# Separate semaphores for the residual tiles, and another order of the modulation transfers, at the start of a mixture-of-experts stage

### What does this kernel compute?

```python
def modulate(x, g, shift, scale):
    return rmsnorm(x, g) * (1 + scale) + shift

def finish_layer(x, o_nsa, o_dn, g1, sh2, sc2, g2, lp):
    x = x + g1 * (jnp.concatenate([o_nsa, o_dn], axis=-1) @ lp['w_out'])
    return x + g2 * hier_moe(modulate(x, lp['norm_ffn_g'], sh2, sc2), lp)
```

### What does the change do?

The residual rows get one semaphore for each tile in place of a common one. The prompt's modulation is asked for ahead of the residual rows, and the samples' modulation behind them, with a semaphore of its own. VectorE waits for the prompt's modulation, then inside the loop for the tile's own residual row, and ahead of tile 4 for the samples' modulation.

```diff
--- before.py
+++ after.py
@@ -2111,7 +2111,8 @@
 
     PS = m.PS
     XR = 3
-    x_in, mod_in, rw_in, rw_ok, split_ok, h_out = sem("r_x_in"), sem("r_mod_in"), sem("r_rw_in"), sem("r_rw_ok"), sem("r_split_ok"), sem("r_h_out")
+    x_in = [sem(f"r_x_in{i}") for i in range(TILES)]
+    mod_in, mods_in, rw_in, rw_ok, split_ok, h_out = sem("r_mod_in"), sem("r_mods_in"), sem("r_rw_in"), sem("r_rw_ok"), sem("r_split_ok"), sem("r_h_out")
     y_ps, x2_ok, sq_ok, rt_ok, h_ok, hT_ps, hT_ok, lg_ps = [sem("r_" + x) for x in ("y_ps", "x2_ok", "sq_ok", "rt_ok", "h_ok", "hT_ps", "hT_ok", "lg_ps")]
     chain, pch, exp_in, exp_ok, cnt_ok, cnt_ps, rank_ps = [sem("r_" + x) for x in ("chain", "pch", "exp_in", "exp_ok", "cnt_ok", "cnt_ps", "rank_ps")]
     lg_ok, ovf_ok, base_ps, put_ok, ids_ps, ids_ok, te_ok, choice_ok = [sem("r_" + x) for x in ("lg_ok", "ovf_ok", "base_ps", "put_ok", "ids_ps", "ids_ok", "te_ok", "choice_ok")]
@@ -2188,10 +2189,13 @@
                 sp.dma_start(wu, t["expert_w_up"][0, e].rearrange("(p k) n -> p k n", k=KD)).then_inc(done, 16)
                 sp.dma_start(wd, t["expert_w_down"][0, e].rearrange("(p c) n -> p c n", c=DC)).then_inc(done, 16)
 
+            sp.dma_start(mod[:, 0].rearrange("p a d -> p (a d)"), m.mod_dram.ap()[0, 2 * D:5 * D].partition_broadcast(P)).then_inc(mod_in, 16)
             for i in range(PT):
-                sp.dma_start(m.x2[:, i, :], t["x_prompt"][0, i * P:(i + 1) * P, :]).then_inc(x_in, 16)
-            sp.dma_start(m.x2[0:NB * TS, PT, :], t["x_sample"].rearrange("b j d -> (b j) d")).then_inc(x_in, 16)
-            spread_rows(sp, m, mod, 2, 3, mod_in)
+                sp.dma_start(m.x2[:, i, :], t["x_prompt"][0, i * P:(i + 1) * P, :]).then_inc(x_in[i], 16)
+            sp.dma_start(m.x2[0:NB * TS, PT, :], t["x_sample"].rearrange("b j d -> (b j) d")).then_inc(x_in[PT], 16)
+            for b in range(NB):
+                sp.dma_start(mod[b * TS:(b + 1) * TS, 1].rearrange("p a d -> p (a d)"),
+                             m.mod_dram.ap()[1 + b, 2 * D:5 * D].partition_broadcast(TS)).then_inc(mods_in, 16)
             for n in range(3):
                 load_base(n)
             sp.wait_ge(y_ps, TILES)
@@ -2528,9 +2532,11 @@
             V.tensor_scalar(tri[:, 1, :], emp[:, :], 0.0, 1.0, ALU.is_ge, ALU.mult)
             V.tensor_scalar(cst[:, :], own[:, :], -1.0, float(T * (NE - 1)), ALU.mult, ALU.add)
             link(V.memset(lg[:, :, :], 0.0))
-            dve.wait_ge(x_in, 16 * TILES)
-            dve.wait_ge(mod_in, 16 * SPREAD_DMAS)
+            dve.wait_ge(mod_in, 16)
             for i in range(TILES):
+                dve.wait_ge(x_in[i], 16)
+                if i == PT:
+                    dve.wait_ge(mods_in, 16 * NB)
                 residual(i)
                 if i:
                     turned(i - 1)
```

### What did one profiled run look like?

The page is one execution under the profiler, slowest core; times in us unless marked ns, Lnnn a source line. Parts: engine busy times, 40 slices in busy tenths (PEclk is TensorE's granted clock), DMA queues, the critical chain, the costliest instruction groups (busy, mean ns, idle before and its releaser), DMA issues. The chain is left out here.

```text
span 1125.8 us, 20418 instructions
## 1 busy us (share of the span) xinstructions
PE 980.1 (87%) x7999; PEld 640.1 (57%) x7999; DVE 441.5 (39%) x899; ACT 311.7 (28%) x706; POOL 268.1 (24%) x392
## 2 busy tenths in 40 slices
PE   3899999998999999898899998894799888678866
PEld 0556777776666768787455664454455454444432
DVE  3210000024665257675578760456322222222216
ACT  5100000003563123233477540111132222222222
POOL 6000000231002049500356431000233333233310
PEclk9899999999998989899899998895799988798888
DMA  9995326134700030000744336708499999999934
GB/s 332 357 348 218 141 106 150 34 103 131 257 7 1 2 46 3 3 3 7 187 111 127 92 126 197 313 2 347 164 390 402 393 375 357 362 366 363 375 134 172
DMA packets 86870, 214.01 MB, mean 190 GB/s; under 512 B 31477, under 2 KB 54701, under 8 KB 71086
## 3 DMA queue, kind: packets, MB, share of 16 engines
q1 hardware_dynamic: 73874, 188.93, 47.8%
q0 software_dynamic: 10144, 20.47, 5.8%
q10 hardware_dynamic: 2756, 3.27, 0.8%
HBM read 254.83 MB, written 29.75 MB: 253 GB/s over the span
## 5 line engine op out<-in xcount | busy, mean ns | idle before, releaser
L2268 POOL DMA_INDIRECT ys_dram<-late,ids x49 | 45.3, 924 | 184.7 <-ACT late L2466 175.3
L2638 DVE COPY mixT<-PS 128x128 f32<-128x128 f32 x49 | 14.3, 292 | 177.2 <-PE PS L2377 128.6
L514 PE MATMUL PS<-hT,wring 128*128 128x288 f32 x256 | 83.5, 408 | 0.0
L515 PE MATMUL PS<-hT,wring 128*128 128x288 f32 x256 | 83.0, 406 | 0.0
L2358 PE MATMUL PS<-ring,mixT 128*64 128x256 f32 x304 | 74.7, 402 | 5.9 <-DMA ring<-in_expert_w_down_dram 3.5
L2359 PE MATMUL PS<-ring,mixT 128*64 128x256 f32 x304 | 74.8, 402 | 0.0
L2262 POOL DMA_INDIRECT mixT<-h_dram,ids x49 | 46.5, 950 | 117.6 <-DVE ids L2605 96.6
L2358 PEld LDWEIGHTS PS<-ring,mixT 128*64 128x64 f32 x304 | 44.2, 148 | 37.2 <-issue 16.4
L2292 PE MATMUL PS<-late,mixT 128*128 128x512 f32 x128 | 59.9, 630 | 1.7 <-PEq L2686 1.7
L565 POOL DMA_DIRECT2D late<-in_cache_cmp_k_dram x32 | 17.2, 537 | 171.6 <-issue 171.6
L514 PEld LDWEIGHTS PS<-hT,wring 128*128 128x128 f32 x256 | 48.2, 190 | 16.7 <-issue 2.1
(11 more groups left out here) (539 smaller groups left out, 2182.2 us busy)
## 6 DMA issues: line engine op xcount, KB each, us to landing
ring<-in_expert_w_gate_dram SPq DMA_DIRECT2D x25, 1024.0 KB
ring<-in_expert_w_up_dram SPq DMA_DIRECT2D x25, 1024.0 KB
ring<-in_expert_w_down_dram SPq DMA_DIRECT2D x25, 1024.0 KB
late<-in_w_ada_dram SPq DMA_DIRECT2D x8, 2048.0 KB
late<-in_expert_w_gate_dram SPq DMA_DIRECT2D x8, 1024.0 KB
late<-in_expert_w_up_dram SPq DMA_DIRECT2D x8, 1024.0 KB
late<-in_expert_w_down_dram SPq DMA_DIRECT2D x8, 1024.0 KB
mod_r<-in_expert_w_gate_dram SPq DMA_DIRECT2D x8, 1024.0 KB
```

The source lines that it names most:

```text
L514: MM(PS[:, b, 0:HALF], lhs, hT[:, k, 0:HALF], **s)
L515: last = MM(PS[:, b + 1, 0:HALF], lhs, hT[:, k, HALF:NTOK], **s)
L2268: pool.indirect_dma_start(m.ys_dram.ap(), bass.IndirectOffsetOnAxis(ap=ids[:, 1, j:j + 1], axis=0), yr[:, n % 2, :], None, bounds_check=LA ...
```

### How fast was the old version?

| | us |
|---|---|
| median of 3 runs | 1127.95 |
| lowest, highest | 1125.54, 1132.44 |
| profiled execution, its own time | 1127.39 |
| its span | 1125.8 |
| PE, DVE, ACT, POOL busy in the span | 980.1, 441.5, 311.7, 268.1 |

### What happened to the run time?

The edit hardly moved the run time (-0.47%).

| | kernel before | changed kernel |
|---|---|---|
| median, us | 1127.44 (7 runs) | 1122.70 (7 runs) |
| lowest to highest, us | 1125.54 to 1132.44 | 1120.95 to 1125.46 |
| span of the profiled execution, us | 1125.8 | 1120.4 |

The ratio is 0.9953, 95% interval 0.9934 to 0.9971: by the interval the change makes the kernel faster by 3.3 to 7.4 us; the ratio stands for 5.3 us, and the medians lie 4.7 us apart. The forecast was 1121.8 us, in a range of 1117.0 to 1127.5.

The account below looks back on a forecast made before the run. It took VectorE's wait for all transfers, with TensorE idling behind it, as the bound; 3.17 idle, 1.07 transposes and 1.93 projection made 6.2 us, nearly all kept: 1121.8 us, range 1117.0 to 1127.5.

Parts of the forecast that it names:

- What bounded the stage's start: Start of last stage: VectorE waits for all residual and modulation transfers until 706.29 us; TensorE idles 3.17 us for its row.
- TensorE comes back slow: After the idle time: first transposes take 1.97 us against 0.90, the third projection 15.67 us against 13.74.
- The sum, 3.17 + 1.07 + 1.93 = 6.2 us: Start of last stage: 3.17 us of idle, 1.07 of transposes and 1.93 of projection go, 6.2 us in all.
- The gain passes through routing and the expert weights' stream to the end: After the projections: routing, gathers and weight stream all move forward together, keeping nearly all of the 6.2 us.
- The prompt's modulation and tile 0's residual row, asked for first, land at about 693: Ahead of tile 0: 1.5 MB and 0.5 MB in place of 4.5 MB land at about 693; tile 0 can start at 698.5.
- The way to the other side: Weight stream does not start sooner or misaligns with gathers, giving back 6 us and more; slower by over 1%: 0.03.

Follow-up runs that it names:

- the seventh: Kernel before with three extra unused 128x512 products on TensorE between projection 1 and tile 0's transposes; 1126.52 us against 1128.99, ratio 0.9981.
- seven calls: Kernel before with seven extra unused 128x512 products on TensorE between projection 1 and tile 0's transposes; 1128.44 us against 1127.77, ratio 1.0011.

### Why was the prediction right?

The main cause of the measured gain (ratio 0.9953, interval 0.9934 to 0.9971) is that tile 0 no longer waits for the samples' modulation rows, which only tile 4 uses. With that wait alone moved to tile 4, all transfers in their old order, the kernel took 1121.70 us against 1127.77; with the new order of transfers and all waits put back ahead of tile 0, it took 1127.72.

- *What bounded the stage's start: VectorE waiting for all transfers, and TensorE for VectorE.* Right. Before, VectorE was released by the modulation transfer at 706.3 us; after, it was released by the first projection and started at 699.32. The 3.17 us that TensorE idled ahead of the first transposes are gone.
- *TensorE comes back slow, which costs as much again: 1.07 us in the transposes and 1.93 us in the third projection.* Right, and shown to be the clock. From 710 to 720 us the granted clock was 0.71 on average before and 1.00 after. With TensorE kept busy by products that nothing uses, while the wait stayed, the clock stayed at 1.00, transposes and projection took 0.88 and 13.73 us with 420 GB/s of transfers beside them, and the time fell by 0.6 to 3.6 us. The Trainium skill, on its page TensorE: Matmul & The Clock Gate, section What's actually happening, says that a hardware block sets the clock "based on how busy the PE has been recently", at 1.2 or at 2.4 GHz; the traces agree, with 0.50 granted from 715 to 720 us behind the idle time in the kernel before, and 1.00 from 710 to 720 us in the changed kernel.
- *The sum, 3.17 + 1.07 + 1.93 = 6.2 us.* Right in the two traces: counted from TensorE's first product of the stage, the third projection ended at 44.71 us and not at 50.96, 6.25 us sooner. The medians differ by 4.7 us, and 6.2 lies inside the interval of 3.3 to 7.4 us. The moment at which VectorE is released varies from one execution to the next: in three traces with the wait and the order of the kernel before it came 23.5 to 25.6 us after the first product. So one trace of before is one draw of the idle time, and that the two traces differ by the predicted sum to within 0.1 us is partly luck.
- *The gain passes through routing and the expert weights' stream to the end.* Right. Behind the third projection both spans had 392.9 us left. With tile 0 made to wait for an expert's weights too, the first gather came 19.2 us later and the end 18.9 us later. The weights of experts 3 to 5 go into memory that the projection, the modulation and the normalized rows free, and were asked for 5.2 to 5.4 us sooner in the changed kernel; each later expert's go into a slot that an earlier expert frees. So all of the stream behind the first three experts moves with this work. The lead is not the same at every step of the expert loop: it was 3.9 us at the transfer near 830 us, and 5.4 us at the end.
- *The prompt's modulation and tile 0's residual row, asked for first, land at about 693, well ahead of need.* In time, as far as the trace shows. In the changed kernel the modulation was asked for at 682.77 us and took 7.2 us to land, so it was there at about 690; by the proportion that gave 693 (24 us for 4.5 MB) its 1.5 MB alone would take 8.0 us. For tile 0's residual row the trace gives no landing; the last of the four prompt rows took 13.0 us, to about 697.7, and VectorE started at 699.32. The new order was not needed for the gain: with only the samples' wait moved, and the prompt's modulation asked for behind the residual rows, VectorE started at 701.76, and the first tile's normalized row was ready 1.85 us before TensorE could use it. The new order raises that margin to 4.8 us. A semaphore for each residual tile was not needed either, as the kernel without them was as fast (1121.70 us).
- *The way to the other side: the weight stream does not move with the routing.* It did not happen; what was left of the span behind the third projection stayed within 392.1 to 393.1 us in six traces out of seven, and was 389.9 us in the seventh.

### What carries over to other kernels?

A common wait on several transfers costs the landing of the last one, so ask of each consumer which of them it reads, and give the ones that are read much later a semaphore of their own; here that was worth the whole gain, and the order of the requests nothing that the times show. When such a wait makes TensorE idle, add to the idle time what the next matmuls lose at the lower clock, here 3.0 us on top of 3.17. Whether the sum reaches the end is read from what the later stage waits for: a stream whose slots are freed by the work itself moves with the work.

### What was not expected of the hardware?

An f32 product of 128x512 shows as two records of 0.43 us at the granted clock of 1.00: seven calls took 6.01 us and three took 2.58. The lower clock followed an idle time of TensorE of only 2.08 us, in the kernel with the new order and all waits put back: the granted clock was 1.00 from 710 to 712 us and 0.53 from 714 to 716, the transposes took 1.95 us in place of 0.9, and the third projection 14.55 in place of 13.7. After an idle time of 20.79 us, with the wait for an expert's weights added, the loss was no greater than after the 3.17 us of the kernel before: 1.97 and 15.43 us against 1.97 and 15.67.
